# Half the modulation weights loaded ahead of the small tables, and the convolution states turned in the first stage

## The chip, the core and the metric

The program runs on one core of a Trainium2 chip. Its engines work in parallel, each through its own list of instructions in order: TensorE (products, and turns of a tile by a product with the identity), VectorE, ScalarE, GpSimd, and SyncE, which issues most of the DMAs. Semaphores order them against each other. The metric is the device time of one execution in microseconds; lower is better. Times in the rows count from the start of the execution's span.

## The reference

One inference step of a two-layer trunk: layer 0 mixes tokens by a short gated convolution, layer 1 by latent attention, and each is followed by a gated feed-forward part with a convolution. 1024 prompt tokens and 8 sample tokens go through it; the sample tokens bring convolution states. Only the beginning matters here:

```python
m = (jax.nn.silu(c) @ p['mod_w'][i] + p['mod_b'][i]).reshape(B, 1, N_MOD, D_MODEL)
sh1, sc1, g1, sh2, sc2, g2 = (m[:, :, k] for k in range(N_MOD))
h = rmsnorm(x, p['norm_mix_pre'][i]) * (1 + sc1) + sh1
...
b_gate, c_gate, v = jnp.split(h @ w_in, 3, axis=-1)
y, buf = causal_dwconv(c_gate * v, prev, conv_w)
return (b_gate * y) @ w_out, buf
```

`prev` is the state: for a sample token the two earlier values of each channel, which the convolution multiplies by its first two taps.

## The kernel before

All 1032 tokens are held with channels on the partitions (8 tiles of 128 channels), in three token thirds of 344 columns. A product in float32 precision is three products: high part by high part, low by high, high by low. So each weight block of 128 output channels (512 KB, `w_raw`) is rounded by ScalarE (`w_hi`, line 1053) and subtracted by VectorE (`w_lo`, line 1573) before TensorE uses it. Five buffers take the blocks of the first stage in turn; blocks 0 to 23 are `first["sc"]` and what follows it.

**The opening.** SyncE loads the conditioning vectors, x (two DMAs of 2 MB) and the sample tokens, then eleven small tables into `packs` (48 KB at most, `vrows`), the convolution states (`mix_in`: 16 rows of 1024 values, 64 KB; `ffn_in`: 16 rows of 2 x 2816, 352 KB; together 0.42 MB, each on 16 partitions), and then pieces 0 to 7 of the modulation weights (`mod_raw`, 1 MB each). TensorE turns x, the tables and the states, multiplies the pieces (`mod_product`) with three token statistics between them (`first_stat`: sums of squares over channels), spreads the inverse roots (`first_spread`) and turns the finished modulation row (`mod_turn`). Two pieces share a semaphore in `cols_in`, so piece 0 waits for piece 1 too, and so on.

VectorE sums the squares, does a Newton step for the root, and then `vectors_in`: it copies the turned tables, forms the taps of the states (products of state and convolution weight, `taps`), and counts `setup_e` up to 3. Behind that come the splits of blocks 0 and 1 (`lo_to(1)`), `mod_finish(0)`, and the modulated h: for each tile `u`, then ScalarE's `h_hi`, then `h_lo`.

**The first stage.** For each third, `pair_tiles` multiplies every tile of h as soon as it is there with blocks 0 and 1. Then follow block 2 (`up_part(b + 2, ...)`), modulation pieces 8 to 10 (`mods_after(2)`), block 3, and so on, three blocks and some pieces for each of 8 gates. Of each gate VectorE does

```python
lo_to(b + 4)
...
dve.tensor_tensor(chunked(a_sb[:, 2:2 + T]), chunked(a_sb[:, 2:2 + T]), upset(1 - f % 2), ALU.mult
                  ).then_inc(mul_done, 1)
```

(line 1938 is this product), and TensorE's next gate waits for `mul_done`. Pieces 8 to 11 go into buffers that lie over the staging space of tables and states; therefore SyncE waits for `setup_e` at 3 before it loads them, and block 4 is loaded behind them:

```python
if KD <= j < KD + 4:
    sp.wait_ge(setup_e, 3)
    sp.wait_ge(mod_mm, KD)
```

GpSimd stores x to memory for later stages once piece 6 has been multiplied.

Of the kernel before, what the change touches and what calls it, by code (L numbers as in the profile page):

```python
# [159 lines left out]
def build(nc, ins, outs):  # L160
# [254 lines left out]
    with ExitStack() as ctx:  # L415
# [171 lines left out]
        SUM_RAW = {"Z5": 1, "Y7": 2, "Y6": 3, "Z3": 4}  # L587
        SUM_SPLIT = {"Y6": 1, "Z5": 2, "Y7": 3, "Z3": 4}

        def parts_of(d):  # L590
            return PARTS8 if d % 2 == 0 else PARTS22

# [104 lines left out]
        def _(sp):  # L697
            def load(n, src):

                k = blocks[n]  # L700
                wait(sp, w_done, k.before)
                sp.dma_start(w_raw[k.slot][:, 0:k.kt, :], src).then_inc(raw_ready[k.slot], 16)

            def vrows(t, r0, src):
                sp.dma_start(packs[r0:r0 + src.shape[0], t, :], src).then_inc(vec_in, 16)

            def load_mod(j):
                dst, b, _ = mod_tile(j)
# [3 lines that stand above are left out]
                if j >= KD + 4:  # L712
                    sp.wait_ge(mod_mm, j - 3)
                sp.dma_start(dst[:], mod_src(j)).then_inc(cols_in[b], 16)
# [3 lines left out]
            for z in range(2):  # L718
                sp.dma_start(x_in[:, 4 * z:4 * z + 4, :], x_prompt[512 * z:512 * z + 512, :].rearrange("(t p) d -> p t d", p=P)
                             ).then_inc(x_loaded[z], 16)  # L720
            sp.dma_start(xs_in[:], x_sample).then_inc(x_loaded[1], 16)
            vrows(0, 0, mod_b.rearrange("l (m p) -> (l m) p", p=P))
            vrows(0, 96, sc_conv_w.rearrange("k (m p) -> (k m) p", p=P))
            vrows(0, 120, qa_norm.rearrange("l (m p) -> (l m) p", p=P))
# [3 lines left out]
            vrows(1, 64, ffn_conv_b.rearrange("l (m p) -> (l m) p", p=P))  # L728
            for l in range(2):
                vrows(2 + l, 0, ffn_conv_w[l].rearrange("k (m p) -> (k m) p", p=P))  # L730
            sp.dma_start(mix_in[:], state_mix.rearrange("b k d -> (b k) d")).then_inc(state_loaded, 16)
            sp.dma_start(ffn_in[:], state_ffn.rearrange("l b k d -> (b k) l d")).then_inc(state_loaded, 16)
            for j in range(KD):
                load_mod(j)
            def load_down(d, w):
                src = w.rearrange("(k p) m -> p k m", p=P)
                n = first[DOWN[d]]
                if d % 2 == 0:
                    for m in range(KD):
                        load(n + m, src[:, :, m * P:(m + 1) * P])  # L740
                else:
                    q = d // 2 * NOP
                    sp.wait_ge(dve_out, X_HALVES + q + fast_ready("Z3", NF - 2))
                    freed = {1: "Y6", 2: "Y7", 3: "Y4", 4: "Z3"}
                    for c in range(NU):
                        for m in range(KD):
                            for k0, k1 in PARTS22:
                                u = n - first[DOWN[d]]
                                if u in freed:
                                    sp.wait_ge(pe_out, X_TURNS + q + fast_at(freed[u], NF - 1) + 1)  # L750
                                load(n, src[:, k0:k1, m * P:(m + 1) * P])
                                n += 1
# [23 lines left out]
            for f in range(KD):  # L776
                for u, c in enumerate((D, 2 * D, 0)):
                    n = 3 * f + u
                    if n == 0 or n == 2:
                        sp.wait_ge(mod_mm, n + 2)  # L780
                    if n == 4:
                        for j in range(KD, KD + 4):
                            load_mod(j)
                        sp.wait_ge(h_ready, NU)
                        sp.wait_ge(x_saved, 16 * NU)
                    load(n, block_cols(sc_w_in, c + f * P))
                    for j in range(KD + 4, 6 * KD):
                        if MOD_PART[j - 4] + 5 == n:
                            load_mod(j)
# [766 lines left out]
        def _(dve):  # L1556
# [7 lines left out]
            def settle():  # L1564

                dve.wait_ge(dve_step, steps())
# [31 lines left out]
            def vectors_in():  # L1598
                dve.wait_ge(setup_t, 2)
                for t, r in enumerate((125, 108, 66, 66)):  # L1600
                    step(dve.tensor_copy(vec[:, t, 0:r], bank(0)[:, t * P:t * P + r]))
                settle()
                dve.wait_ge(setup_t, 5)
                taps(bank(2)[:, 0:2 * NS * KD], KD, v_scw, prev_mix[:])
                for l, src in enumerate((bank(2)[:, P:P + 2 * NS * KF], bank(1)[:, P:P + 2 * NS * KF])):
                    taps(src, KF, vec[:, 2 + l, :], prev_ffn[:, l])
                dve.sem_inc(setup_e, 1)

            def mod(l, kind):
# [133 lines left out]
            for c in range(NU):  # L1743
                rs_in(c + 1)
                wait(dve, h_ready, c)
                A, B, x, rs_c, n = mod(0, 1), mod(0, 0), xT[:, :, up_cols(c)], bank((4, 5, 7)[c])[:, 0:UC], UC
                if c == NU - 1:
                    n = PL
                    modulate_s(c, x, u8, A, B, rs_c)
                for m in range(KD + 1):  # L1750
                    if m < KD:
                        dve.scalar_tensor_tensor(u8[:, m, 0:n], x[:, m, 0:n], A[:, m, 0:1], rs_c[:, 0:n], ALU.mult, ALU.mult
                                                 ).then_inc(u_ready, 1)
                    if m:
                        h_low(c, u8, B, [m - 1], hk_ready)

            def act_lo_group(d, i):
                c, k0, k1 = groups_of(d)[i]
# [589 lines left out]
        def _(pe):  # L2348
# [54 lines left out]
            for n in range(2 * (KT_TOK + 1)):  # L2403
# [9 lines left out]
                    ins = trans(bank(3 + n % 3)[:, k * P:k * P + w], src)  # L2413
                ins.then_inc(pe_out, 1)
            pe.wait_ge(setup_e, 2)
            pe.wait_ge(vec_in, 16 * 11)
            for t, r in enumerate((125, 108, 66, 66)):
                ins = trans(bank(0)[:, t * P:t * P + r], packs[0:r, t, :])
            ins.then_inc(setup_t, 1)
            pe.wait_ge(state_loaded, 32)  # L2420
            for k in range(KD):
                ins = trans(bank(2)[:, k * 2 * NS:(k + 1) * 2 * NS], mix_in[:, k * P:(k + 1) * P])
            ins.then_inc(setup_t, 1)
            for l in range(2):
                for k in range(KF):
                    ins = trans(bank(2 - l)[:, P + k * 2 * NS:P + (k + 1) * 2 * NS], ffn_in[:, l, k * P:(k + 1) * P])
                ins.then_inc(setup_t, 1)
            for j in range(4):
                mod_product(j)
            first_stat(0)  # L2430
            mod_product(4)
            first_stat(1)
            mod_product(5)
# [3 lines left out]
            mod_product(7)  # L2437
            for c in (1, 2):
                first_spread(c)
            pe.wait_ge(setup_e, 3)  # L2440
            mod_turn(0)

            def stat_x(q, j):
# [162 lines left out]
            b = first["sc"]  # L2606
            for n in (b, b + 1):
                pe.wait_ge(w_ready, blocks[n].done)
            for c in range(NU):
                pair_tiles(b, b + 1, c, (KD - 1) * c, c)  # L2610
            pe.wait_ge(a_e, 1)
            up_part(b + 2, 0, range(NU))
            mods_after(2)
            for f in range(1, KD):
                p, n = f % 2, b + 3 * f
# [405 lines left out]
```

## Time and profile before

| What | Value |
| --- | --- |
| Median of 3 runs | 2604.68 us (2601.63 to 2607.7) |
| Profiled execution | 2601.92 us, its span 2600.1 us |
| TensorE busy | 2457.7 us, 95% of the span |
| VectorE busy | 1631.9 us, 63% |
| ScalarE busy | 949.3 us, 37% |
| GpSimd busy | 139.7 us, 5% |
| Mean granted TensorE clock | 0.982 |
| HBM read and written | 289.19 MB and 51.82 MB |

The span runs from the first to the last instruction; 1.8 us of the execution lie around it. The shares are means over stages with different limits, so the opening, about 80 of 2600 us, has to be read by itself. In the rows PE is TensorE and PEld its weight loads, DVE VectorE, ACT ScalarE, POOL GpSimd, SPq what SyncE issues.

### The profile page before, as it was taken

The page shows a single profiled execution, that of the slowest core. Times are in us where ns is not written, and L with a number is a line of the kernel's source. Part 1 is how long each engine was busy: PE and PEld are TensorE (multiplying, and loading weights), DVE is VectorE, ACT ScalarE, POOL GpSimd, SP SyncE. Part 2 cuts the span into 40 slices and gives each one's busy share as a digit, 9 for nine tenths or more (in the row PEclk, how much of TensorE's full clock was granted, in tenths as well). Part 3 has the DMA queues.
Part 4 walks back from the last instruction along what each step waited for, and adds up shares of the span by engine and source line. Part 5 has one row for each costly group of instructions (what it writes and reads, how often), then busy time and mean ns, then how long its engine had stood idle before and what let it go on. Part 6 is the DMA issues. An engine that isn't in the chain of part 4 may idle for free. (4 is left out here: it accounts for less than half of the span.)

```text
span 2600.1 us, 45041 instructions
## 1 busy us (share of the span) xinstructions
PE 2457.7 (95%) x19182; PEld 2328.5 (90%) x19182; DVE 1631.9 (63%) x2528; ACT 949.3 (37%) x1633; POOL 139.7 (5%) x213
## 2 busy tenths in 40 slices
PE   7999999899999999999999998779899999989997
PEld 5888999899999989998985887569899999989996
DVE  5422247887777764665355667967787777764553
ACT  4211124533333334543333664034533333334432
POOL 1000000000000000000002000210000000010000
PEclk8999999999999999999999999999999999999998
DMA  9677232222222266553210033872222222265653
GB/s 346 222 257 271 85 102 98 77 90 74 74 74 91 67 212 191 176 169 124 70 33 21 21 144 126 343 259 78 73 87 85 74 74 74 85 201 179 182 169 108
DMA packets 325191, 343.70 MB, mean 132 GB/s; under 512 B 14701, under 2 KB 297106, under 8 KB 312381
## 3 DMA queue, kind: packets, MB, share of 16 engines
q1 hardware_dynamic: 301393, 205.48, 25.8%
q0 software_dynamic: 23600, 135.35, 13.9%
q8 instruction: 152, 2.49, 0.4%
q14 instruction: 46, 0.38, 0.0%
HBM read 289.19 MB, written 51.82 MB: 131 GB/s over the span
## 5 line engine op out<-in xcount | busy, mean ns | idle before, releaser
L1573 DVE TENSOR_TENSOR w_lo<-w_raw,w_hi 128x1024 fp32r<-128x1024 f32 (+1 forms) x198 | 227.2, 1159 | 217.9 <-ACT w_hi L1053 217.2
L1053 ACT ACTIVATE w_hi<-w_raw 128x1024 fp32r<-128x1024 f32 (+1 forms) x198 | 197.4, 1006 | 314.5 <-DMA w_raw<-in_ffn_w_out 150.3
L2473 PE MATMUL ps<-h_hi,w_hi 128*128 128x344 f32 x816 | 266.2, 326 | 7.9 <-DVE h_lo L1692 3.4
L2475 PE MATMUL ps<-h_hi,w_lo 128*128 128x344 f32 x816 | 262.5, 322 | 0.0
L2474 PE MATMUL ps<-h_lo,w_hi 128*128 128x344 f32 x816 | 262.4, 322 | 0.0
L2532 PE MATMUL ps<-h_hi,w_hi 128*128 128x344 f32 x608 | 197.2, 324 | 3.9 <-DVE h_lo L1761 2.4
L2534 PE MATMUL ps<-h_hi,w_lo 128*128 128x344 f32 x608 | 194.8, 320 | 0.0
L2533 PE MATMUL ps<-h_lo,w_hi 128*128 128x344 f32 x608 | 194.6, 320 | 0.0
L1312 ACT ACTIVATE op_hi_Y<-op_raw_Y 128x512 fp32r<-128x512 f32 x80 | 50.6, 632 | 332.9 <-DVE op_raw_Y L1992 170.4
L2473 PEld LDWEIGHTS ps<-h_hi,w_hi 128*128 128x128 f32 x816 | 155.0, 190 | 14.4 <-issue 4.3
L2475 PEld LDWEIGHTS ps<-h_hi,w_lo 128*128 128x128 f32 x816 | 155.1, 190 | 0.0
L2474 PEld LDWEIGHTS ps<-h_lo,w_hi 128*128 128x128 f32 x816 | 154.8, 190 | 0.0
L2532 PE MATMUL ps<-kept_hi,w_hi 128*128 128x344 f32 x448 | 144.7, 323 | 9.7 <-DVE w_lo L1573 7.7
L2534 PE MATMUL ps<-kept_hi,w_lo 128*128 128x344 f32 x448 | 143.9, 321 | 0.0
L2533 PE MATMUL ps<-kept_lo,w_hi 128*128 128x344 f32 x448 | 143.6, 321 | 0.0
L2647 PE MATMUL ps<-h_hi,op_hi_X 128*128 128x258 f32 x640 | 130.0, 284 | 1.6 <-ACT p_sb L1317 1.4
L2647 PE MATMUL ps<-s_lo_Y,op_hi_Y 128*128 128x258 f32 x640 | 129.8, 284 | 0.0
L2647 PE MATMUL ps<-h_lo,op_hi_X 128*128 128x258 f32 x640 | 129.6, 284 | 0.0
L2647 PE MATMUL ps<-h_hi,op_lo_X 128*128 128x258 f32 x640 | 129.6, 284 | 0.0
L2647 PE MATMUL ps<-s_hi_Y,op_hi_Y 128*128 128x258 f32 x640 | 129.3, 283 | 0.0
L2647 PE MATMUL ps<-s_hi_Y,op_lo_Y 128*128 128x258 f32 x640 | 128.6, 282 | 0.0
L2532 PEld LDWEIGHTS ps<-h_hi,w_hi 128*128 128x128 f32 x608 | 114.9, 189 | 4.3 <-issue 2.5
(408 smaller groups left out, 6366.9 us busy)
## 6 DMA issues: line engine op xcount, KB each, us to landing
w_raw<-in_ffn_w_out SPq DMA_DIRECT2D x96, 512.0 KB, 4.1
mod_late<-in_mod_w SPq DMA_DIRECT2D x40, 1024.0 KB, 10.1
fr<-in_ffn_w_in SPq DMA_DIRECT2D x80, 512.0 KB, 4.9
act_d<-g_sb POOLq DMA_DIRECT2D x36, 516.0 KB, 5.7
w_raw<-in_ffn_w_out SPq DMA_DIRECT2D x48, 384.0 KB, 3.4
xc<-x_d POOLq DMA_DIRECT2D x12, 1376.0 KB, 7.5
x_d<-xc POOLq DMA_DIRECT2D x9, 1376.0 KB, 5.4
w_raw<-in_sc_w_in SPq DMA_DIRECT2D x24, 512.0 KB, 3.8
```

Source lines behind the costliest of these rows:

```text
L1053: act.activation(w_hi[k.slot][:, 0:k.kt, :], w_raw[k.slot][:, 0:k.kt, :], ACT.Copy).then_inc(hi_ready, 1)
L1312: act.activation(op_hi[op][:], fast_raw(op, i), ACT.Copy).then_inc(act_out, 1)
L1573: dve.tensor_tensor(w_lo[k.slot][:, 0:k.kt, :], w_raw[k.slot][:, 0:k.kt, :], w_hi[k.slot][:, 0:k.kt, :].bitcast(F32), ALU.subtract).then_i ...
L2473: pe.matmul(o, w_hi[k.slot][:, t, :], h_hi[:, t, up_cols(c)], start=t == 0, stop=False)
L2474: pe.matmul(o, w_hi[k.slot][:, t, :], h_lo[:, t, up_cols(c)], start=False, stop=False)
L2475: ins = pe.matmul(o, w_lo[k.slot][:, t, :], h_hi[:, t, up_cols(c)], start=False, stop=t == KD - 1)
L2532: pe.matmul(o, w_hi[k.slot][:, t, :], hi, start=k0 + t == 0, stop=False)
L2533: pe.matmul(o, w_hi[k.slot][:, t, :], lo, start=False, stop=False)
L2534: ins = pe.matmul(o, w_lo[k.slot][:, t, :], hi, start=False, stop=k0 + t == parts[-1][1] - 1)
L2647: ins = pe.matmul(o[:, z, :], w[:, t, :], h[:, t, z * QT:(z + 1) * QT], start=op in ("X1", "Y6", "Z5") and t == 0 and n == 0, stop=t == KH ...
```

## The change

Four things change. SyncE issues modulation pieces 0 to 3 ahead of the tables, and the states between block 1 and block 2. TensorE multiplies pieces 0 to 3 ahead of the turn of the tables, and turns the states behind the pair products, into other PSUM banks. VectorE forms the taps in a function of its own, `states_in`, behind the whole of h; it is there that `setup_e` now reaches 3, and TensorE's wait for it moves from `mod_turn(0)` to `mods_after(2)`. And TensorE does twenty products of block 0 with itself into a bank that the pair products overwrite, ahead of the first of them.

```diff
@@ block.sync
             sp.dma_start(xs_in[:], x_sample).then_inc(x_loaded[1], 16)
+            for j in range(KD // 2):
+                load_mod(j)
             vrows(0, 0, mod_b.rearrange("l (m p) -> (l m) p", p=P))
...
-            sp.dma_start(mix_in[:], state_mix.rearrange("b k d -> (b k) d")).then_inc(state_loaded, 16)
-            sp.dma_start(ffn_in[:], state_ffn.rearrange("l b k d -> (b k) l d")).then_inc(state_loaded, 16)
-            for j in range(KD):
+            for j in range(KD // 2, KD):
                 load_mod(j)
...
                     load(n, block_cols(sc_w_in, c + f * P))
+                    if n == 1:
+                        sp.dma_start(mix_in[:], state_mix.rearrange("b k d -> (b k) d")).then_inc(state_loaded, 16)
+                        sp.dma_start(ffn_in[:], state_ffn.rearrange("l b k d -> (b k) l d")).then_inc(state_loaded, 16)
@@ block.vector
                 settle()
+
+            def states_in():
                 dve.wait_ge(setup_t, 5)
-                taps(bank(2)[:, 0:2 * NS * KD], KD, v_scw, prev_mix[:])
-                for l, src in enumerate((bank(2)[:, P:P + 2 * NS * KF], bank(1)[:, P:P + 2 * NS * KF])):
-                    taps(src, KF, vec[:, 2 + l, :], prev_ffn[:, l])
+                taps(bank(6)[:, 0:2 * NS * KD], KD, v_scw, prev_mix[:])
+                for l in range(2):
+                    taps(state_ps(l), KF, vec[:, 2 + l, :], prev_ffn[:, l])
                 dve.sem_inc(setup_e, 1)
...
                         h_low(c, u8, B, [m - 1], hk_ready)
+
+            states_in()
@@ block.tensor
             pe.wait_ge(setup_e, 2)
+            for j in range(4):
+                mod_product(j)
+            first_stat(0)
             pe.wait_ge(vec_in, 16 * 11)
             for t, r in enumerate((125, 108, 66, 66)):
                 ins = trans(bank(0)[:, t * P:t * P + r], packs[0:r, t, :])
             ins.then_inc(setup_t, 1)
-            pe.wait_ge(state_loaded, 32)
-            for k in range(KD):
-                ins = trans(bank(2)[:, k * 2 * NS:(k + 1) * 2 * NS], mix_in[:, k * P:(k + 1) * P])
...
-            for j in range(4):
-                mod_product(j)
-            first_stat(0)
             mod_product(4)
...
-            pe.wait_ge(setup_e, 3)
             mod_turn(0)
...
+            w0 = w_hi[blocks[b].slot]
+            for _ in range(20):
+                pe.matmul(bank(1)[:, 0:2 * P], w0[:, 0, :], w0[:, 0:2, :].rearrange("p k n -> p (k n)"), start=True, stop=True)
             for c in range(NU):
                 pair_tiles(b, b + 1, c, (KD - 1) * c, c)
+            pe.wait_ge(state_loaded, 32)
+            for k in range(KD):
+                ins = trans(bank(6)[:, k * 2 * NS:(k + 1) * 2 * NS], mix_in[:, k * P:(k + 1) * P])
+            ins.then_inc(setup_t, 1)
+            for l in range(2):
+                for k in range(KF):
+                    ins = trans(state_ps(l)[:, k * 2 * NS:(k + 1) * 2 * NS], ffn_in[:, l, k * P:(k + 1) * P])
+                ins.then_inc(setup_t, 1)
             pe.wait_ge(a_e, 1)
             up_part(b + 2, 0, range(NU))
+            pe.wait_ge(setup_e, 3)
             mods_after(2)
```

`state_ps(l)` is a slice of bank 6 for l = 0 and of bank 7 for l = 1.

On TensorE, before, from the turn of the tables (`packs`) to the second statistic; `ident` marks turns, `mod_raw_138` to `145` are pieces 0 to 7, `ones` with `ss` a statistic:

```order
L2351 MATMUL ps<-ident,packs 128x125
L2351 MATMUL ps<-ident,packs 128x108
L2351 MATMUL ps<-ident,packs 128x66 x2
L2351 MATMUL ps<-ident,mix_in 128x16 x8
L2351 MATMUL ps<-ident,ffn_in 128x16 x44
L2361 MATMUL ps<-mod_raw_138,csT 9x256 x8
L2361 MATMUL ps<-mod_raw_139,csT 9x256 x8
L2361 MATMUL ps<-mod_raw_140,csT 9x256 x8
L2361 MATMUL ps<-mod_raw_141,csT 9x256 x8
L2388 MATMUL ps<-ones,ss_0_153 86x1 x4
L2361 MATMUL ps<-mod_raw_142,csT 9x256 x8
L2388 MATMUL ps<-ones,ss_1_154 86x1 x4
```

The same place after the change (its line numbers are higher):

```order
L2373 MATMUL ps<-mod_raw_138,csT 9x256 x8
L2373 MATMUL ps<-mod_raw_139,csT 9x256 x8
L2373 MATMUL ps<-mod_raw_140,csT 9x256 x8
L2373 MATMUL ps<-mod_raw_141,csT 9x256 x8
L2400 MATMUL ps<-ones,ss_0_153 86x1 x4
L2363 MATMUL ps<-ident,packs 128x125
L2363 MATMUL ps<-ident,packs 128x108
L2363 MATMUL ps<-ident,packs 128x66 x2
L2373 MATMUL ps<-mod_raw_142,csT 9x256 x8
L2400 MATMUL ps<-ones,ss_1_154 86x1 x4
```

The four pieces and the first statistic now stand ahead of the tables, and the 52 turns of states are gone from here.

On VectorE, before, from the last tile of h to the product of the first gate; `w_lo_64`, `65`, `66` and the second `62` are the splits of blocks 2 to 5:

```order
L1692 SCALAR_TENSOR_TENSOR h_lo<-u_150,modv,h_hi 128x336 x2
L1573 TENSOR_TENSOR w_lo_64<-w_raw_55,w_hi_73 128x1024
L1926 TENSOR_SCALAR part_135<-part_135 128x1
L1920 MEMSET a_sb 128x2
L1573 TENSOR_TENSOR w_lo_65<-w_raw_56,w_hi_74 128x1024
L1573 TENSOR_TENSOR w_lo_66<-w_raw_57,w_hi_75 128x1024
L1938 TENSOR_TENSOR a_sb<-a_sb,ps 128x1032
```

After the change, the start of the same place:

```order
L1702 SCALAR_TENSOR_TENSOR h_lo<-u_150,modv,h_hi 128x336 x2
L1600 TENSOR_TENSOR prev_mix<-ps,vec 128x64
L1600 TENSOR_TENSOR ptmp<-ps,vec 128x64
L1603 TENSOR_TENSOR prev_mix<-prev_mix,ptmp 128x64
L1600 TENSOR_TENSOR prev_ffn<-ps,vec 128x176
L1600 TENSOR_TENSOR ptmp<-ps,vec 128x176
L1603 TENSOR_TENSOR prev_ffn<-prev_ffn,ptmp 128x176
...
L1581 TENSOR_TENSOR w_lo_64<-w_raw_55,w_hi_73 128x1024
```

The nine tap instructions (three for the mixer, three for each of the two feed-forward layers, of which one set is shown) now stand between the last tile of h and the split of block 2; the rows behind it are those of before.

## Rows read from the trace of the kernel before

**Rows 1.** Busy time of each engine in one window, then TensorE's clock and DMA.

```profile
78.60:340.00 261.40, 261.38 (x2063) 238.51 (x2064) 73.44 (x96) 35.19 (x40) 7.57 (x11) 1.00 0.58 205
```

**Rows 2.** Timeline of TensorE, 36 to 48 us: start, duration, instruction, idle before.

```profile
36.04 1.62 PE L2361 MATMUL ps<-mod_raw,csT 128*9 128x256 f32 x16 [2.35 <-DMA mod_raw<-in_mod_w]
...
38.85 1.90 PE L2361 MATMUL ps<-mod_raw,csT 128*9 128x256 f32 x16
40.67 1.33 PE L2388 MATMUL ps<-ones,ss_x 128*86 128x1 f32 x8
...
47.23 0.63 PE L2351 MATMUL ps<-ident,mrow 128*128 128x128 f32 x4
```

**Rows 3.** Timeline of VectorE and ScalarE, 33 to 51 us.

```profile
33.45 3.62 DVE L1652 TENSOR_TENSOR ss_x<-ss_x,sqs 128x344 f32<-128x344 f32 x6 [0.56 <-ACT sqs L1079]
...
43.88 1.06 ACT L1053 ACTIVATE w_hi<-w_raw 128x1024 fp32r<-128x1024 f32 x1 [0.35 <-DMA w_raw<-in_sc_w_in]
44.41 0.23 DVE L1592 TENSOR_TENSOR prev_mix<-ps,vec 128x64 f32<-128x64 f32 x1
...
46.68 0.34 DVE L1595 TENSOR_TENSOR prev_ffn<-prev_ffn,ptmp 128x176 f32<-128x176 f32 x1
47.17 2.36 DVE L1573 TENSOR_TENSOR w_lo<-w_raw,w_hi 128x1024 fp32r<-128x1024 f32 x2
...
50.12 1.06 DVE L1752 SCALAR_TENSOR_TENSOR u<-xT,modv,ps 128x344 f32<-128x344 f32 x2
```

**Rows 4.** Timeline of TensorE and VectorE, 77 to 93 us.

```profile
77.53 0.32 PE L2500 MATMUL ps<-h_hi,w_lo 128*128 128x344 f32 x1
...
78.62 0.42 PE L2473 MATMUL ps<-h_hi,w_hi 128*128 128x344 f32 x1 [0.77 <-ACT a_sb L1265]
...
82.59 1.22 DVE L1938 TENSOR_TENSOR a_sb<-a_sb,ps 128x1032 f32<-128x1032 f32 x1
...
92.83 0.43 PE L2473 MATMUL ps<-h_hi,w_hi 128*128 128x344 f32 x1
```

**Rows 5.** DMA packets, 13.2:15.2, 15.2:20.2 and 23:35 us, and landings of the modulation pieces.

```profile
DMA packets 599, 0.58 MB, mean 289 GB/s; under 512 B 158, under 2 KB 519, under 8 KB 590
...
DMA packets 92, 0.56 MB, mean 111 GB/s; under 512 B 28, under 2 KB 32, under 8 KB 34
...
DMA packets 701, 5.11 MB, mean 426 GB/s; under 512 B 78, under 2 KB 78, under 8 KB 78
...
L714 SPq DMA_DIRECT2D mod_raw<-in_mod_w x8: 418/458/1201, 8.2 to 12.9; - x8
...
DMA to landing us min/median/max: 15.1/21.4/28.1
```

**Rows 6.** Windows as in rows 1; the last of turns (line 2351) on TensorE alone.

```profile
36.30:46.50 10.20, 10.20 (x85) 4.80 (x78) 4.26 (x19) 2.28 (x5) 1.98 (x3) 0.50 1.05 351
47.90:52.00 4.10, 0.00 (x0) 0.00 (x0) 3.86 (x9) 1.07 (x2) 3.99 (x8) 0.76 1.02 310
52.00:56.70 4.70, 4.64 (x16) 4.67 (x17) 4.70 (x11) 2.72 (x5) 0.00 (x0) 0.50 0.99 354
...
21.50:22.60 1.10, 1.10 (x21) 1.00 1.02 432
```

**Rows 7.** What SyncE issued from 90.22 and 104.44 us, and the last landings of each group.

```profile
90.22 0.37 SPq L702 DMA_DIRECT2D w_raw<-in_sc_w_in  x1
...
L714 SPq DMA_DIRECT2D mod_late<-in_mod_w x1: 328/328/328, 93.0 to 93.0; - x1
...
DMA to landing us min/median/max: 12.0/12.0/12.0
...
104.44 0.38 SPq L702 DMA_DIRECT2D w_raw<-in_sc_w_in  x1
...
L714 SPq DMA_DIRECT2D mod_late<-in_mod_w x1: 328/328/328, 107.2 to 107.2; - x1
...
DMA to landing us min/median/max: 10.0/10.0/10.0
```

More of the change, by code:

```diff
@@ L588, in build, with state_ps @@
         SUM_SPLIT = {"Y6": 1, "Z5": 2, "Y7": 3, "Z3": 4}
+        def state_ps(l):
+            return bank(6)[:, P:P + 2 * NS * KF] if l == 0 else bank(7)[:, 0:2 * NS * KF]
         def parts_of(d):
@@ L2419, in _ @@
             ins.then_inc(setup_t, 1)
-            pe.wait_ge(state_loaded, 32)
-            for k in range(KD):
-                ins = trans(bank(2)[:, k * 2 * NS:(k + 1) * 2 * NS], mix_in[:, k * P:(k + 1) * P])
[L2423 to L2427, printed above, removed]
-            for j in range(4):
-                mod_product(j)
-            first_stat(0)
             mod_product(4)
```

## The prediction

> **What bounds the kernel now.** I read the views in this order: the page and its 40 slices, a table of windows over the first stage, the timelines of the first 93 us on each engine, then the DMA view of single stretches.
>
> From 78.6 to 340 us the reader should see one thing: TensorE is busy for 261.38 of 261.40 us [rows 1]. It is the bound there, so whatever moves its work at 78.6 moves what follows by as much. Only the time before can gain or lose.
>
> In that opening the chain changes hands. TensorE takes the modulation pieces as they land, two by two, since two pieces share a semaphore: pieces 4 and 5 let it go on at 36.04 [rows 2]. VectorE has the last sum of squares at 33.45 + 3.62 = 37.07 [rows 3], but TensorE comes to that statistic only at 40.67, and ends the turn of the modulation row at 47.86 [rows 2]. VectorE is later still: newton step and vector copies until 44.41, the taps of the states until 47.02, two weight splits until 49.53; the first u tile starts at 50.12 [rows 3]. From there VectorE makes the 24 tiles of h, and the pair products over all three token thirds end at 77.85. TensorE takes up block 2 at 78.62, and after it and modulation pieces 8 to 10 it starts block 3 at 92.83 [rows 4]. I compare these four marks: u at 50.12, end of pairs 77.85, block 2 at 78.62, block 3 at 92.83.
>
> **Part 1: weights ahead of tables, states later.** SyncE's queue is worked off in order. Between 13.2 and 15.2 the tables pass: 519 packets under 2 KB, with the stream still at 289 GB/s. Between 15.2 and 20.2 hardly anything passes: 92 packets, 0.56 MB, 111 GB/s, against 426 GB/s once the modulation stream runs freely [rows 5]. So the slow 5 us belong to the states (0.42 MB, all of it to 16 partitions), not to the tables. Only some 0.14 MB of the stretch are not states and must still pass, 0.3 to 0.4 us. With the states behind blocks 0 and 1, modulation pieces 4 to 7 land about 4.6 us earlier: piece 7 at 36.4 instead of 12.9 + 28.1 = 41.0 [rows 5], pieces 4 and 5 at about 31.4 instead of 36.0. Being ahead of the tables brings pieces 0 to 3 forward further, but nothing waits for those.
>
> The Trainium skill, page "DMA: Bandwidth & Descriptors", section "Rules for kernel authors", says that many small transfers should be merged, since below 64 KB one pays mostly overhead. By it the eleven tables of 1 to 48 KB are the dear part, and as pieces 4 to 7 still stand behind them only the states' bytes are saved. The packets speak against that here [rows 5]; what it would give is the first rival.
>
> What is late next is the last sum of squares, at 37.07, which the change leaves where it is. Two products, a statistic and the wait before it fit between 31.4 and that moment at half clock too (1.62 + 1.33 + 1.90 = 4.9 us [rows 2]). So the tail that ran from 40.67 to 47.86 runs from 37.07 and ends at 44.26, 3.6 us earlier. VectorE has no taps in front of it any more: the copies end at 44.41 − 3.6 = 40.8, the two splits (2.36 us) at 43.2. Block 1, rounded on arrival at 43.88 [rows 3], comes 4.6 us earlier and is in time. So the first u tile starts 0.7 us after the turn, at 45.0: **−5.1 us**. Ends: −6.7 if the tail has the full clock (its products and statistics in half their time; the splits are last then, and u starts at 43.4), −2.5 if the stream saves only the states' bytes (0.42 MB at 426 GB/s, 1.0 us: the tail starts at 39.7, u at 47.6). I take −5.1, since that tail ran at 0.50 of the clock [rows 6] and after the change it follows sparser work than before. GpSimd's three stores of x wait for piece 6 and so start earlier with it; nothing reads them before 75 us.
>
> **Part 2: twenty extra products.** They stand between the turn and the first pair product, where TensorE had nothing to do from 47.86 to 52.0. A product of 344 columns takes 4.70 / 16 = 0.29 us at half clock [rows 6], one of 256 about 0.215, so twenty take 4.3 us: 44.3 to 48.6, against the first h at 45.0 + 1.9 = 46.9. The 1.7 us are hidden: 24 tiles of six products need 21 us at full clock, while the pairs end 27.7 us after the first u in before, because VectorE sets their pace. Cost 0; without that cover 1.7. End of pairs: 77.85 − 5.1 = 72.75.
>
> **Part 3: states turned in the first stage.** This is the loss. After the pairs TensorE turns 8 + 44 state tiles, 21 in 1.10 us at full clock [rows 6], so 2.8 us. VectorE stands at the taps until the last turn, and behind them in its order is the split of block 2, which TensorE needs next. Taps 44.41 to 47.02 [rows 3], 2.6 us; split 1.2; hand-offs some 0.4. So the gap is 7.0 us instead of 0.77, and TensorE takes up block 2 at 79.75 instead of 78.62. The gain of 5.1 is spent: **+1.1 us**.
>
> Of this gap TensorE idles 4.2 us, and that has a second price. In before it idled from 47.9 to 52.0, and the next 4.7 us ran at 0.50 of the clock [rows 6]. The same here costs 4.7 / 2 = **2.4 us**. Ends: 0 if the clock holds, 5.1 for a spell like the 10.2 us from 36.3 [rows 6]; I take 2.4, since dense products follow here as they did at 52.0.
>
> **Part 4: a wait in SyncE's queue.** SyncE holds modulation pieces 8 to 11 until the third count of setup_e, which VectorE gives after the taps: right after 47.02 in before, at 72.75 + 2.8 + 2.6 + 0.2 = 78.4 now. They still reach TensorE in time (piece 10 at about 78.4 + 11 = 89.4, needed at 93). But block 4 stands behind these 4 MB in the queue. VectorE splits block 4 before it multiplies the first gate, and TensorE's block 3 waits for that product, which began at 82.59 in before [rows 4].
>
> The price: block 8 and three pieces, asked for from 104.44, were all there at 107.2 + 10.0 = 117.2, after 12.8 us; block 7 and three pieces, from 90.22 to 93.0 + 12.0, took 14.8 [rows 7]. A fourth piece adds 2.5 us (in the opening eight pieces landed from 23.3 to 41.0 [rows 5]). So 15.3 us, up to 17.3; the lower end is 13.7, with four pieces at 2.5, a block of half the bytes and some 2.4 us before the first lands. I take 15.3: the stores that slowed the group of 90.22 are absent here. Block 4 is there at 78.5 + 15.3 = 93.8; rounding 1.06, split 1.2, product 1.2, hand-offs 0.3: block 3 may start at 97.6.
>
> On TensorE's own path it could start at 79.75 + (92.83 − 78.62 = 14.2) + 2.4 = 96.3. The later one decides: 97.6 instead of 92.83, **+4.8 us**. The slow clock is thus mostly hidden in the wait. Afterwards pieces 11 to 14 and blocks 5 to 7 come several us before their use, and the old rhythm returns, shifted.
>
> **Sum.** −5.1 (opening) + 6.2 (gap of 7.0 for 0.77) + 3.7 (from block 2 to block 3) = +4.8 us. On the profiled execution: 2601.92 + 4.8 = 2606.7 us. That execution lies 2.8 us under the median of the three runs, 2604.68, so for a median I forecast **2609.5 us**. A measurement of this kernel can tell about 0.2% (5.2 us) from no change; the forecast is just inside.
>
> **The rivals.**
> 1. *Slower: the tables were the slow stretch.* Then the opening gains 2.5, pairs end at 75.35, block 4 is there at 96.4 and block 3 starts at 100.2: +7.4, a median of 2612.1. For it: the eleven tables do pass in that stretch, with small packets; against it: they are through by 15.2 [rows 5]. 10%. This is the case that the rule of the Trainium skill, page "DMA: Bandwidth & Descriptors", would lead to.
> 2. *Slower: block 4 comes so late that the clock falls once more.* It decides from a landing 17 us after the request: block 3 then starts at 99.6 (+6.8), TensorE has idled 3 us before it, and a second spell at 0.50 adds 2.4: +9.2, 2613.9. The group from 90.22 speaks for it; against it, nothing else loads heavily at that time. 25%.
> 3. *Faster: block 2 does not wait for the taps.* If the gap stayed at 0.77 us, the opening's gain would be kept, −5.1 to −6.7, some 2599. That needs the split ahead of the taps, and VectorE's order has it behind. 5%.
> 4. *The change is what it says, at the good ends:* u at 43.4 and a landing after 13.7 us put block 3 at 94.4, +1.6, 2606.3. This is the lower end of the forecast, not a case of its own.
>
> **How the numbers follow.** The forecast with its bounds (+1.6 to +6.8) has 60%, 10 of them above 5.2 us. So faster 5%, within 0.2% 50%, slower 10 + 25 + 10 = 45%. The range is 2604 to 2615: its low end leaves out rival 3 alone, and its high end takes in rival 2 with one us for the spread of the runs.
>
> **What would show it.** Right: the third statistic on TensorE at 37 to 38; the first u near 45; a gap of about 7 us between pairs and block 2 with taps and a split in it, and a clock of 0.50 behind it; SyncE issuing pieces 8 to 11 near 78; ScalarE's rounding of block 4 waiting for DMA until about 94, block 3 near 97. Wrong: a first u at 47 or later (part 1), block 2 taken up within 2 us (part 3), a rounding of block 4 before 90 (part 4), or later waits of TensorE that take up the shift.

## The result and the profile after

Measured over 11 executions each, the changed kernel takes 2612.14 us (median; 2604.57 to 2618.83) and the kernel before 2601.63 us (2596.46 to 2611.36). The ratio is 1.0029, 95% interval 1.0016 to 1.0043: slower by 7.5 us, between 4.2 and 11.2 (the means differ by 7.3 us, the medians by 10.5). The forecast was 2609.5 us and +4.8 us; the time lies in its range of 2604 to 2615. The change is clearly slower; that it costs more than the 5.2 us (0.2%) which the prediction took for the limit of what can be told is likely, but not certain.

First TensorE in the changed kernel, a timeline that answers to [rows 2] and [rows 4]. L2373 are modulation products, L2400 is a statistic, L2363 a turn, L2614 are the twenty extra products, L2501 to L2503 are pairs, L2476 is a block.

```profile
37.52 1.33 PE L2400 MATMUL ps<-ones,ss_x 128*86 128x1 f32 x8 [0.77 <-DVE ss_x L1662]
...
45.05 0.66 PE L2363 MATMUL ps<-ident,mrow 128*128 128x128 f32 x4 [0.69 <-ACT mrow L1077]
...
45.92 2.63 PE L2614 MATMUL ps<-w_hi 128*128 128x256 f32 x20 [0.21 <-DVE w_lo L1581]
48.39 0.32 PE L2501 MATMUL ps<-h_hi,w_hi 128*128 128x344 f32 x1
...
73.81 0.32 PE L2503 MATMUL ps<-h_hi,w_lo 128*128 128x344 f32 x1
74.06 0.66 PE L2363 MATMUL ps<-ident,mix_in 16*128 16x16 f32 x8
74.58 2.88 PE L2363 MATMUL ps<-ident,ffn_in 16*128 16x16 f32 x44
81.62 0.63 PE L2476 MATMUL ps<-h_hi,w_hi 128*128 128x344 f32 x1 [4.17 <-DVE w_lo L1581]
...
94.60 2.78 PE L2373 MATMUL ps<-mod_late,csT 128*9 128x256 f32 x48
98.70 0.42 PE L2476 MATMUL ps<-h_hi,w_hi 128*128 128x344 f32 x1 [1.33 <-DVE a_sb L1950]
```

The third statistic waits for VectorE's last sum of squares and no longer stands behind late modulation pieces. The pairs end at 73.81 + 0.32 = 74.13, 3.7 us earlier than before. Then the order reverses: turns, 4.17 us of idle time, block 2 three microseconds later than before, and block 3 at 98.70 after another wait.

Then VectorE and ScalarE, which answer to [rows 3] and to VectorE's row of [rows 4].

```profile
43.46 1.06 ACT L1061 ACTIVATE w_hi<-w_raw 128x1024 fp32r<-128x1024 f32 x1 [3.08 <-DMA w_raw<-in_sc_w_in]
44.42 0.58 ACT L1077 ACTIVATE mrow<-ps 128x512 f32<-128x512 f32 x1
...
46.42 1.06 DVE L1762 SCALAR_TENSOR_TENSOR u<-xT,modv,ps 128x344 f32<-128x344 f32 x2
...
72.10 0.57 DVE L1702 SCALAR_TENSOR_TENSOR h_lo<-u,modv,h_hi 128x336 fp32r<-128x336 f32 x1 [0.17 <-ACT h_hi L1115]
77.49 0.22 DVE L1600 TENSOR_TENSOR prev_mix<-ps,vec 128x64 f32<-128x64 f32 x1 [4.82 <-PE ps L2363]
...
79.76 0.34 DVE L1603 TENSOR_TENSOR prev_ffn<-prev_ffn,ptmp 128x176 f32<-128x176 f32 x1
80.25 1.23 DVE L1581 TENSOR_TENSOR w_lo<-w_raw,w_hi 128x1024 fp32r<-128x1024 f32 x1
...
95.19 1.06 ACT L1061 ACTIVATE w_hi<-w_raw 128x1024 fp32r<-128x1024 f32 x1 [20.32 <-DMA w_raw<-in_sc_w_in]
...
97.43 1.22 DVE L1950 TENSOR_TENSOR a_sb<-a_sb,ps 128x1032 f32<-128x1032 f32 x1
```

The first u starts 3.7 us earlier than before. ScalarE copies the modulation row (`mrow`) only behind the rounding of block 1, for which it waited until 43.46, and TensorE's turn of that row at 45.05 waits for the copy. VectorE stands idle from 72.67 to 77.49, until the last pairs and the turns are through, makes the taps, and only then the split at 80.25 for which TensorE's block 2 waits. Block 4 is rounded at 95.19, after 20.32 us of waiting for its DMA; the product that block 3 needs follows at 97.43. SyncE shows why the block is late (its timeline answers to [rows 7]):

```profile
80.19 2.00 SPq L718 DMA_DIRECT2D mod_late<-in_mod_w  x4
```

The four pieces ahead of block 4 are asked for right after the taps, and block 4 is there 15.0 us later. The windows around the gap, with the columns of [rows 1]:

```profile
77.50:81.60 4.10, 0.00 (x0) 0.01 (x1) 3.74 (x13) 0.00 (x0) 0.00 (x0) 0.57 0.16 24
81.60:84.70 3.10, 3.08 (x11) 3.10 (x12) 1.22 (x1) 0.00 (x0) 2.79 (x4) 0.50 0.92 359
```

TensorE is idle in the first and restarts at 0.50 of the clock, its lower level (1.2 GHz), in the second.

Behind block 3 the shift stays as it is for hundreds of microseconds. A mark for it is the second group of three modulation pieces on TensorE; a late one is a load that GpSimd issues in the next stage. Each is shown in the kernel before and then in the changed one:

```profile
104.34 2.78 PE L2361 MATMUL ps<-mod_late,csT 128*9 128x256 f32 x48
```

```profile
110.20 2.78 PE L2373 MATMUL ps<-mod_late,csT 128*9 128x256 f32 x48
```

```profile
431.66 0.53 POOL L894 DMA_DIRECT2D xc<-x_d  x1 [18.61 <-DVE h_lo L1692]
```

```profile
437.52 0.53 POOL L902 DMA_DIRECT2D xc<-x_d  x1 [18.61 <-DVE h_lo L1702]
```

That is +5.86 us at both. The spans of the two profiled executions differ by more, 2611.0 − 2600.1 = 10.9 us; a second profile of each (below) shows what this rest is.

### The profile page after: what moved, and what is told of

Same layout as the page of the kernel before. It is cut to its first block and busy times, and to the rows that moved or that the text cites. A ratio compares the mean times of both kernels' runs of the same rounds, so it can differ in the third digit from the quotient of the medians.

```text
span 2611.0 us, 45081 instructions
## 1 busy us (share of the span) xinstructions
PE 2467.4 (94%) x19202; PEld 2338.6 (90%) x19202; DVE 1632.2 (63%) x2528; ACT 949.5 (36%) x1633; POOL 140.1 (5%) x213
## 5 line engine op out<-in xcount | busy, mean ns | idle before, releaser
L2476 PE MATMUL ps<-h_hi,w_hi 128*128 128x344 f32 x816 | 267.0, 327 | 12.6 <-DVE w_lo L1581 4.2
L2476 PEld LDWEIGHTS ps<-h_hi,w_hi 128*128 128x128 f32 x816 | 155.6, 191 | 19.0 <-issue 8.1
```

Of the source, the lines that this page charges most:

```text
L2476: pe.matmul(o, w_hi[k.slot][:, t, :], h_hi[:, t, up_cols(c)], start=t == 0, stop=False)
```

## The experiments

All were made from the changed kernel, except the second profile of the kernel before. The table gives the marks of each profile (start in us), the shift of the second group of pieces against 104.34, and the ratio of the time to the kernel before, for the kernels that were executed often enough to have one (the others were executed once).

| Kernel | u | block 2 | block 3 | shift | ratio (95%) |
| --- | --- | --- | --- | --- | --- |
| before | 50.12 | 78.62 | 92.83 | 0 | 1 |
| before, second profile | 50.38 | 78.90 | 93.11 | +0.28 | |
| changed | 46.42 | 81.62 | 98.70 | +5.86 | 1.0029 (1.0016 to 1.0043) |
| changed, second profile | 46.42 | 81.62 | 98.83 | +5.99 | |
| split first | 46.19 | 77.16 | 98.40 | +7.22 | 1.0033 (1.0020 to 1.0046) |
| block 4 first | 45.16 | 80.36 | 96.54 | +3.71 | 1.0019 (1.0007 to 1.0032) |
| both | 46.04 | 77.33 | 94.26 | +1.43 | 0.9997 (0.9984 to 1.0010) |
| states behind block 3 | 45.36 | 80.58 | 97.88 | +5.04 | |
| tables first | 46.60 | 81.82 | 99.03 | +6.19 | |
| no extra products | 44.68 | 79.89 | 97.11 | +4.28 | |
| early turns | 45.76 | 75.18 | 89.97 | −2.87 | 0.9987 (0.9976 to 0.9999) |
| early release | 44.98 | 74.40 | 88.61 | −4.22 | 0.9992 (0.9980 to 1.0004) |

In all six timed kernels the shift lies in the interval of the time (one part in a thousand is 2.6 us). So the opening is enough to explain the times; with intervals 6 to 7 us wide they would not show a further microsecond or two.

**Split first.** VectorE's split of block 2 ahead of the taps:

```diff
             lo_to(2)
+            states_in()
             dve.wait_ge(x_saved, 16 * NU)
```

(and the call behind the tiles of h removed.)

> The changed kernel with one edit: VectorE makes the split of block 2 ahead of the taps of the states (it stands idle there until the last turn). Theory (block 4 decides): TensorE takes up block 2 right behind the turns, at about 77.5 instead of 81.62, but the taps end as before near 80.1, SyncE asks for pieces 8 to 11 at 80.2 as before, block 4 is there at about 95.2, and block 3 starts at 98.7 again, after some 6 us of idle TensorE; the time is that of the changed kernel (0 to +3 us). Rival (the gap of 7.5 us ahead of block 2 is the price): block 3 moves up by the 4.2 us of idle time and some 2.5 us of slow clock to about 92, the time falls by 6 to 7 us.

TensorE in this kernel, timeline and windows:

```profile
77.16 0.43 PE L2475 MATMUL ps<-h_hi,w_hi 128*128 128x344 f32 x1
...
98.40 0.66 PE L2475 MATMUL ps<-h_hi,w_hi 128*128 128x344 f32 x1 [5.40 <-DVE a_sb L1949]
```

```profile
79.00:81.00 2.00, 2.00 (x8) 2.00 (x8) 1.70 (x6) 0.00 (x0) 0.66 (x1) 0.50 0.12 20
93.00:98.40 5.40, 0.00 (x1) 0.00 (x0) 2.42 (x3) 2.48 (x3) 0.00 (x0) 0.71 1.08 319
98.40:101.80 3.40, 3.40 (x12) 3.40 (x13) 3.33 (x6) 1.75 (x2) 0.00 (x0) 0.50 1.05 425
```

The gap ahead of block 2 is gone, 4.5 us are won there, and none of it is left at block 3: the idle time has moved in front of it (5.40 instead of 1.33 us), and the clock is at 0.50 behind it too. At the second group of pieces the kernel is 1.4 us worse than the changed one. So while block 4 is late, the gap ahead of block 2 has no price of its own.

**Block 4 first.** SyncE asks for block 4 ahead of pieces 8 to 11:

```diff
                     if n == 4:
-                        for j in range(KD, KD + 4):
-                            load_mod(j)
                         sp.wait_ge(h_ready, NU)
                         sp.wait_ge(x_saved, 16 * NU)
                     load(n, block_cols(sc_w_in, c + f * P))
+                    if n == 4:
+                        for j in range(KD, KD + 4):
+                            load_mod(j)
```

> The changed kernel with one edit: SyncE asks for block 4 ahead of modulation pieces 8 to 11. Theory: block 4 is asked for at the last tile of h (about 73) and there before 80; block 3 then follows modulation piece 10 on TensorE without a wait, at about 97.4 instead of 98.70, so the time falls by 1.3 us against the changed kernel, since the gap ahead of block 2 and the slow clock behind it stay. Rival (block 4 alone is the price): block 3 comes 4 us or more earlier. Rival (pieces become late): TensorE waits for pieces 8 to 10 instead, no gain.

ScalarE's rounding of block 4, and TensorE, in this kernel:

```profile
75.11 1.06 ACT L1062 ACTIVATE w_hi<-w_raw 128x1024 fp32r<-128x1024 f32 x1 [1.50 <-DMA w_raw<-in_sc_w_in]
```

```profile
80.36 0.63 PE L2477 MATMUL ps<-h_hi,w_hi 128*128 128x344 f32 x1 [4.17 <-DVE w_lo L1582]
...
96.54 0.43 PE L2477 MATMUL ps<-h_hi,w_hi 128*128 128x344 f32 x1
```

Block 4 is there 20 us earlier and block 3 waits for nothing, and yet it starts only 2.16 us earlier. Of these, 1.26 come from a first u that was earlier in this profile; 0.9 are the edit's, for 1.3 expected. TensorE's own path, delayed by the gap ahead of block 2, is the next limit.

**Both edits together.**

> Both edits: the split of block 2 ahead of the taps, and block 4 ahead of pieces 8 to 11. Theory: two waits in parallel, each hiding the other, so only both together pay: block 2 at about 77.5, block 3 at about 92 (91.7 if pieces 8 to 10, asked for at 80.2, come in time; they need to be there by 90.5), 6 to 7 us under the changed kernel, about the time of the kernel before. Rival (the two act independently): the gain is the sum of the two single edits' gains.

TensorE in this kernel, timeline and windows (the first window holds the turns):

```profile
77.33 0.66 PE L2476 MATMUL ps<-h_hi,w_hi 128*128 128x344 f32 x1
...
94.26 0.43 PE L2476 MATMUL ps<-h_hi,w_hi 128*128 128x344 f32 x1
```

```profile
73.70:77.30 3.60, 3.60 (x53) 3.59 (x52) 0.18 (x1) 1.84 (x2) 0.00 (x0) 0.89 0.48 130
77.30:83.10 5.80, 5.80 (x21) 5.78 (x21) 5.23 (x14) 0.00 (x0) 2.31 (x3) 0.50 0.35 100
```

Against the changed kernel's mark the two edits give +1.36 and −2.15 us alone and −4.43 together: each hid the other's gain, and the rival of a plain sum (−0.8) falls. But 6 to 7 us were expected. From block 2 to block 3 it still takes 16.9 us instead of 14.2 in before [rows 4], since the clock falls to 0.50 in the turns themselves: TensorE is busy for all of the 3.60 us there, with 52 turns of 16 columns, and no idle time stands before block 2. Split first shows the same: TensorE goes from the 52 turns straight into block 2 at 77.16, and from 79 to 81 us the clock is at 0.50. The idle time was not what the clock needed to fall.

**A second profile of the changed kernel, and one of the kernel before.**

> The changed kernel once more, for a second profile. Theory: the marks of the opening repeat within 0.3 us (u at 46.4, block 2 at 81.6, block 3 at 98.7), and what the first profile showed beyond the 5.8 us of the opening (another 5 us, in steps between 460 and 1640 us) is scatter and comes at other places or not at all. Rival: those later steps repeat, so the change has a second price late in the program.

> The kernel before once more, for a second profile. In all four later profiles with the new opening a stretch at 0.50 of the clock stands between 948 and 960 us, and the program falls back a further 0.6 to 3.8 us by 1000; in the one profile of before there is none. Theory (scatter): this second profile of before shows such a stretch between 940 and 980 too. Rival (a late price of the change): it shows none.

In its second profile the changed kernel has a span of 2597.7 us, the kernel before one of 2596.6. A window that holds the late stretch, in the first and in the second profile of before:

```profile
938.00:964.00 26.00, 21.62 (x141) 20.05 (x139) 14.69 (x17) 7.97 (x10) 4.13 (x6) 1.00 0.72 231
```

```profile
938.00:964.00 26.00, 21.93 (x135) 20.64 (x134) 15.14 (x18) 7.72 (x10) 4.14 (x6) 0.93 0.68 219
```

The opening repeats (u at 46.42, block 2 at 81.62, block 3 at 98.83, against 98.70). The rest does not: the first profile of the changed kernel lost a further 10.9 − 5.9 = 5.0 us behind the mark, the second gained 2597.7 − 2600.1 − 6.0 = −8.4 us. Over the ten profiles with the new opening this remainder runs from −9.2 to +7.2 us with a mean of −0.6; the second profile of before has −3.8, and the stretch below full clock that its first one lacked. So the late steps are scatter, in which no second price can be seen; one of a few microseconds could hide in it.

**States behind block 3** in SyncE's queue:

```diff
-                    if n == 1:
+                    if n == 3:
                         sp.dma_start(mix_in[:], ...).then_inc(state_loaded, 16)
```

> The changed kernel with the loads of the states behind block 3 in SyncE's queue instead of behind block 1. Theory (the states, on 16 partitions, hold up block 1 that stands ahead of them in the queue: 0.48 MB in the 4 us from 38): ScalarE rounds block 1 right behind block 0, before 41, instead of waiting for it until 43.46; the turn of the modulation row and the first u come 0.5 to 1.4 us earlier, u at 45.0 to 45.9 instead of 46.42, and block 3 by as much before 98.70. Rival (block 1 is late because SyncE takes 10.9 us to issue the two blocks while the queue is full): block 1 stays at 43 and u at 46.4.

ScalarE and VectorE in this kernel; then the DMA packets from 38 to 42 us, in the changed kernel and in this one, and in this one also from 42 to 46 us:

```profile
39.08 1.99 ACT L1061 ACTIVATE w_hi<-w_raw 128x1024 fp32r<-128x1024 f32 x2
...
45.36 1.06 DVE L1762 SCALAR_TENSOR_TENSOR u<-xT,modv,ps 128x344 f32<-128x344 f32 x2
```

```profile
DMA packets 387, 0.48 MB, mean 120 GB/s; under 512 B 26, under 2 KB 355, under 8 KB 362
```

```profile
DMA packets 2097, 1.28 MB, mean 319 GB/s; under 512 B 51, under 2 KB 2067, under 8 KB 2081
```

```profile
DMA packets 169, 0.53 MB, mean 133 GB/s; under 512 B 21, under 2 KB 75, under 8 KB 152
```

Block 1 is rounded right behind block 0, without a wait, although SyncE still takes 15.6 us to issue the four blocks; so the rival falls. The slow stretch now comes later, from 42 us on, when blocks 0 to 3 have passed. With the states behind block 1 its rounding waited in each of seven profiles, for 1.08 to 3.15 us, and began between 41.36 and 43.64; with them behind block 3 it waited in none of three. So the slow stretch of the states [rows 5] had not left the path: it had moved from ahead of the modulation pieces to the side of block 1. What it cost in u is smaller, as the modulation row is nearly as late: u at 44.98 to 45.76 in three profiles, against 44.68 to 46.60 in seven (means 45.4 and 45.9; the two ranges overlap).

**Tables first.** Modulation pieces 0 to 3 behind the tables again:

```diff
-            for j in range(KD // 2):
-                load_mod(j)
             vrows(0, 0, mod_b.rearrange("l (m p) -> (l m) p", p=P))
...
-            for j in range(KD // 2, KD):
+            for j in range(KD):
                 load_mod(j)
```

> The changed kernel with modulation pieces 0 to 3 behind the eleven tables again, the states left behind block 1. Theory of the prediction (the states were the slow stretch, the tables pass quickly): pieces 4 and 5 let TensorE go on within 0.5 us of 31.77, the third statistic stays at 37.5, u within 0.5 us of 46.4. Rival 1 of the prediction (the tables were the slow stretch): pieces 4 and 5 come about 2.6 us later, near 34.3, and u follows.

TensorE and VectorE in this kernel:

```profile
32.07 1.90 PE L2371 MATMUL ps<-mod_raw,csT 128*9 128x256 f32 x16
```

```profile
46.60 1.06 DVE L1760 SCALAR_TENSOR_TENSOR u<-xT,modv,ps 128x344 f32<-128x344 f32 x2
```

The product of piece 4 starts 0.3 us later (32.07 against 31.77) and waits for no DMA, u 0.18 us later. Pieces 0 to 3 do reach TensorE 1.5 to 2.0 us later, but nothing waits for them, as the prediction said. The first half of the change's title, weights ahead of tables, is worth next to nothing in this one profile; rival 1 (2.6 us) falls.

**No extra products**: the twenty products ahead of the pairs left out.

> The changed kernel without the twenty extra products ahead of the pairs. Theory of the prediction (they are hidden: VectorE sets the pace of the pairs): u within 0.3 us of 46.4 to 46.5, the first pair product still near 48.4, pairs end near 74.1 and block 3 starts near 98.7, all within 0.5 us, whether the clock stands at 0.50 at the first pairs or not. Rival (they keep the clock up, and it counts): the first pairs run at 0.50 for 5 us or more, pairs end 1 us or more later.

In this kernel TensorE's first pair product, and two windows:

```profile
46.63 0.40 PE L2501 MATMUL ps<-h_hi,w_hi 128*128 128x344 f32 x1 [2.66 <-DVE h_lo L1702]
```

```profile
43.90:46.60 2.70, 0.07 (x1) 0.01 (x1) 2.36 (x7) 1.06 (x2) 2.70 (x7) 1.00 1.15 356
46.60:52.00 5.40, 5.37 (x34) 5.32 (x35) 5.40 (x12) 3.06 (x6) 2.03 (x5) 1.00 1.03 373
```

Block 1 happened to land early here (rounded at 41.36, not 43.46), so all marks lie 1.6 to 1.8 us ahead of the changed kernel's, against the letter of the expectation. Counted from u (44.68) nothing changes: the first pair product follows after 1.95 us (1.97 with the extra products) and block 2 after 35.21 (35.20). The clock stays at 1.00 without them, behind 2.7 us of idle TensorE. In this one profile the products neither cost nor give anything.

**Early turns.** Both edits, the states behind block 3, and 30 of the 52 turns between the second and the third token third of the pairs:

```diff
             for c in range(NU):
                 pair_tiles(b, b + 1, c, (KD - 1) * c, c)
+                if c == 1:
+                    pe.wait_ge(state_loaded, 32)
+                    for k in range(KD):
+                        ins = trans(bank(6)[:, k * 2 * NS:(k + 1) * 2 * NS], mix_in[:, k * P:(k + 1) * P])
+                    ins.then_inc(setup_t, 1)
+                    for k in range(KF):
+                        ins = trans(state_ps(0)[:, k * 2 * NS:(k + 1) * 2 * NS], ffn_in[:, 0, k * P:(k + 1) * P])
+                    ins.then_inc(setup_t, 1)
```

> Both edits (split of block 2 ahead of the taps, block 4 ahead of pieces 8 to 11), the states behind block 3, and 30 of the 52 turns made between the second and the third token third of the pair products, where TensorE waits for VectorE anyway (22 stay behind the pairs). Theory: u at 45 to 45.9, pairs end about 73.3, 22 turns take 1.5 us, block 2 at 75.0 (before: 78.62); block 3 at 89.2 if the clock holds (14.2 us as in before), at 91.6 if it falls to 0.50 behind the turns again; so 1 to 3.6 us under the kernel before, 8 to 11 us under the changed one. Rival (pieces 8 to 10 become the bound): block 2 at 75 but a wait of TensorE for the pieces until about 88, block 3 no earlier than 91.5.

TensorE in this kernel, timeline and windows (30 turns stand in the first window, 22 in the third):

```profile
75.18 0.43 PE L2476 MATMUL ps<-h_hi,w_hi 128*128 128x344 f32 x1
...
88.99 1.05 PE L2373 MATMUL ps<-mod_late,csT 128*9 128x256 f32 x16 [0.38 <-DMA mod_late<-in_mod_w]
89.97 0.42 PE L2476 MATMUL ps<-h_hi,w_hi 128*128 128x344 f32 x1
```

```profile
64.00:66.10 2.10, 2.10 (x32) 2.06 (x32) 1.79 (x6) 1.23 (x4) 0.00 (x0) 1.00 0.00 0
66.10:73.00 6.90, 6.90 (x45) 6.90 (x46) 6.35 (x13) 5.02 (x8) 0.00 (x0) 1.00 0.00 0
73.70:75.20 1.50, 1.50 (x24) 1.46 (x23) 0.00 (x0) 0.74 (x1) 0.00 (x0) 1.00 0.97 287
75.20:82.00 6.80, 6.80 (x44) 6.80 (x44) 6.13 (x14) 1.06 (x1) 2.90 (x4) 1.00 0.45 148
```

With 30 and 22 turns in a row in place of 52 the clock holds behind both, and block 3 starts 2.9 us before its time in the kernel before. The ratio is 0.9987 (0.9976 to 0.9999): this version beats the kernel before by 3.4 us (0.3 to 6.2), if only just, and the changed one by some 11 (3.4 + 7.5). The rival shows in small: TensorE waits 0.38 us for the last of pieces 8 to 10.

**Early release.** The same, with SyncE waiting for the last turn and not for the taps:

```diff
                 if KD <= j < KD + 4:
-                    sp.wait_ge(setup_e, 3)
+                    sp.wait_ge(setup_t, 5)
```

> The kernel with early turns, and SyncE asks for pieces 8 to 11 when the last state is turned instead of when the taps are done (2.6 us sooner, near 75.3 instead of 77.99). Theory: the only wait left between the pairs and block 3 (0.38 us for piece 10, and 1.05 us of products behind it) goes, block 3 starts 0.4 to 0.6 us earlier (3.3 to 3.5 us before the mark of 92.83); the time is that of early turns within the scatter, 0.1 to 0.25% under the kernel before. Rival (the earlier 4 MB collide with the load of block 4): block 4 lands later, but is still in time.

TensorE's first product of block 3 in this kernel:

```profile
88.61 0.43 PE L2476 MATMUL ps<-h_hi,w_hi 128*128 128x344 f32 x1
```

No wait stands between block 2 and block 3 now (14.21 us, as in before), and block 3 starts 4.2 us before the 92.83 of before. In time this can't be told from the early turns, nor from the kernel before: 0.9992 (0.9980 to 1.0004). So that one of the two is faster than before rests on the marks more than on the times.

## Why the prediction was right, and where its terms were off

The sign, the places and the chain were right, and the time lies in the range; each of the three terms was sized somewhat off, and the sum of +4.8 us came out as +5.9 at block 3: −3.7 (opening) + 6.7 (gap of 7.49 for 0.77) + 2.9 (from block 2 to block 3), where −5.1 + 6.2 + 3.7 were forecast.

**Part 1 (forecast −5.1, measured −3.7).** Right: the states were the slow stretch (tables first), and the third statistic starts at 37.52, in the forecast's 37 to 38. Putting the small tables ahead of half the weights or behind them moves the first u by 0.18 us. The Trainium skill, page "DMA: Bandwidth & Descriptors", section "Rules for kernel authors", says that transfers under 64 KB are mostly overhead. Here that overhead is not what the opening waits for. The step that failed is the sentence that block 1 "comes 4.6 us earlier and is in time": it was rounded at 43.46, 0.4 us earlier than before. TensorE's wait for the modulation row behind it is 0.69 of the 1.4 us that are missing; another 0.4 is the last sum of squares, which ended at 37.46 and not at 37.07 as before; the rest stays open. The states were costed as gone from the stream once they stood behind blocks 0 and 1; they slow a block that stands just ahead of them in the queue, as moving them two blocks further back shows.

**Part 2 (0).** Right, by the run without the products. They took 2.6 us at the full clock, where 4.3 at half were forecast.

**Part 3 (gap of 7.0 us).** Measured 81.62 − 74.13 = 7.49: turns to 77.46, 3.3 us where 2.8 were forecast; taps 2.6 as forecast; split 1.2 as forecast. The size of the turns came from a window that shows 21 of them in 1.10 us [rows 6], 52 ns each. But a window counts every instruction that it touches, also one that lies in it only in part: the two halves of that window, asked for by themselves, count 12 each.

```profile
21.50:22.05 0.55, 0.55 (x12) 1.00 0.99 417
22.05:22.60 0.55, 0.55 (x12) 1.00 1.06 447
```

From start to start the eight turns of `mix_in` take 74.58 − 74.06 = 0.52 us, 65 ns each, and 52 of them 3.4. The fall of the clock was forecast, with an incomplete reason: idle time. With both edits it fell without idle time. In the runs 52 turns in a row are followed by a clock of 0.50, 22 or 30 in a row by 1.00. The Trainium skill, page "TensorE: Matmul & The Clock Gate", section "Part 4: PE-mode transpose", says of turns in transpose mode that they do not count as busy in the same way. The trace agrees in so far as the clock fell behind 3.60 us that TensorE spent, but for the end of the last pair, on turns alone; what it is about these turns that lets it fall, no run here shows. What the clock cost between blocks 2 and 3 was 81.62 to 97.38 (94.60 + 2.78), 15.8 us instead of 14.2: 1.6 us for 2.4 forecast, hidden in the wait as the prediction said.

**Part 4 (block 4 after 15.3 us, block 3 at 97.6).** Right in mechanism and size: asked for behind pieces that go out at 80.19, there at 95.19, 15.0 us. (The 2.4 us before a first landing, in the forecast's lower end, stand in no row; the lower end was not needed.) Block 3 starts at 98.70 because the taps ended later by what parts 1 and 3 had lost. That "the later one decides" is shown from both sides: against the changed kernel either wait removed alone gives 1.4 us of loss or 2.2 us of gain (1.26 of them from an earlier u), both removed a gain of 4.4.

**The rivals.** Rival 1 falls, although its 2612.1 us lie nearer to the measured 2612.14 than the forecast's own 2609.5: the time alone would have picked the wrong cause, and the marks decide. Rival 2 needed a landing 17 us after the request (by the prediction's own terms that puts block 3 at 99.3; its 99.6 belongs to 17.3 us) and 3 us of idle TensorE; there were 15.0 and 1.33, and no second fall of the clock. Split first shows that its mechanism is real: 5.40 us of idle time ahead of block 3, and the clock at 0.50 behind it. Rival 3's order, the split ahead of the taps, is slower still by itself (1.0033); it came out ahead of the kernel before only with block 4 ahead of the pieces, the states further back and fewer turns in a row.

The step from +4.8 to "within 0.2%" was the weakest: 4.8 lay 0.4 us under the bound of 5.2, and terms as uncertain as these made slower just as likely. That the median came within 2.6 us of the forecast is luck in part: the kernel before measured 2601.63 over 11 executions, 3.05 us under the 2604.68 that the forecast started from, and the difference of the medians was 10.5 us for 4.8; the two misses partly cancel.

## What to carry to other kernels

Work that is moved off one engine's path lands in the order of every engine that takes part: follow it also through the queue that waits for its semaphore, since here a load behind that wait set the next mark. When two waits run beside each other, taking either one away shows little; judge them only with both gone. A slow transfer is not harmless because it stands behind the urgent one in the same queue: leave distance between them. And a count in a window of a profile is not a count of whole instructions: take a duration per instruction from start to start.

## What the hardware showed that was not expected

- TensorE's clock fell to 0.50 behind 3.6 us of unbroken turns of 16 columns, with no idle time, and stayed at 1.00 behind 1.5 and 2.1 us of them and, in one profile, behind 2.7 us of idleness (the 4.1 us of [rows 6] were followed by 0.50).
- With 0.42 MB of loads to 16 partitions under way, 120 GB/s passed from 38 to 42 us, where 319 passed with these loads two blocks further back in the queue; the block issued just before them was rounded only between 41.4 and 43.6 us.
- Two executions of the changed kernel whose marks (u, block 2, block 3) agree within 0.13 us differ by 13.3 us in span (2611.0 and 2597.7).
